# Strassen's seven products for the gate and up projections of a two-layer encoder in fp32

## The edit

Pairs 0 to 3 of a block stay as they were. For each of the other 18 the 1024 inputs are cut into two halves of four slices and the 512 tokens into two halves of 256, so that the pair is a product of 2x2 quarters (gate and up by input halves, input halves by token halves). Eight products of quarters become seven (Strassen in Winograd's form), each of 4 slices x 3 matmuls of 256 tokens. For this VectorE makes four sums of weight quarters per pair (S1 to S4) and, once per block, four sums of token quarters (T1 to T4, with `x_f` put together from hi and lo again); each sum is split into hi and lo. Some sums of products are made in PSUM, by accumulating onto a bank that holds an earlier product (`first=False`); for the others ScalarE copies a product to SBUF (`keep_*`) and VectorE adds it to a bank (`gate_1`, `up_1`, `up_2`). `hid` is now kept in fp32 alone and split into a ring of 8 slots (`t_hi`, `t_lo`) during the down projection, two passes per feature tile; these slots hold the token sums before.

The core of the diff; the semaphores' declarations, renumbered waits (`upto(t)` counts the tiles that are not in the 18 pairs) and the bodies that only split or copy are cut:

```diff
+PLAIN = 4
+SEVEN = FC - PLAIN
+HS, HW = S // 2, W_COLS // 2
+HID_RING = 8
+
+AT_T3, AT_T2, AT_T4, AT_T1 = 0, 1, 2, 3
+T_ORDER = [AT_T3, AT_T1, AT_T2, AT_T4]
...
@@ -160,9 +190,16 @@
 
 
     at["top"] = U
-    hid = sb("hid", [P, FC, 2, S], F32R)
-    hid_f = sb("hid_f", [P, FC, 2, S], F32, U)
+    hid = sb("hid", [P, FC, S])
+    t_hi = sb("t_hi", [P, HID_RING, S], F32R)
+    t_lo = sb("t_lo", [P, HID_RING, S], F32R)
+    up = sb("up", [P, 2, S])
+    m1 = sb("m1", [P, HS])
+    m7 = sb("m7", [P, HS])
+    u2 = sb("u2", [P, HS])
     end_f = at["top"]
+    x_f = sb("x_f", [P, DC, S], F32, at["hid"] + 4 * S * (FC - 2 * DC))
+    t_f = sb("t_f", [P, 4, DC // 2, HS], F32, at["hid"] + 4 * S * (FC - DC))
...
             def raw_free(t):
-                if raw_before(t) >= 0:
-                    sp.wait_ge(w_lo_ready, raw_before(t) + 1)
+                last = raw_before(t)
+                if last < 0:
+                    return
+                if pair_of_seven(last) is not None:
+                    f, c = pair_of_seven(last)
+                    sp.wait_ge(s4_ready, SEVEN * f + c + 1)
+                else:
+                    sp.wait_ge(w_lo_ready, upto(last))
 
...
+                def a_high(c):
+                    t = T + 2 * (PLAIN + c)
+                    act.wait_ge(raw_landed[t % 4], raw_count(t))
+                    if c > 0:
+                        act.wait_ge(p2_done, n0 + c)
                     else:
-                        hid_high(p // 2 - 1)
-                for k in range(FC - LAST_K):
+                        act.wait_ge(tiles_done, upto(T + 4))
+                    nc.scalar.copy(w_hi[:, 0, :], raw[:, t % 4, :]).then_inc(hi_a, 1)
+
...
+                def s4_high(c):
+                    act.wait_ge(s4_ready, n0 + c + 1)
+                    if c > 0:
+                        act.wait_ge(p3_done, n0 + c)
+                    nc.scalar.copy(w_hi[:, 2, 0:HW], work[:, 1, HW:]).then_inc(hi_4, 1)
+
...
+                def keep_p1(c):
+                    act.wait_ge(p1_done, n0 + c + 1)
+                    if n0 + c > 0:
+                        act.wait_ge(c11_ready, n0 + c)
+                    nc.scalar.copy(m1[:, :], ps[:, 3 * (c % 2), 0:HS]).then_inc(m1_ready, 1)
+
+                def keep_p7(c):
+                    act.wait_ge(p7_done, n0 + c + 1)
+                    if n0 + c > 0:
+                        act.wait_ge(c22_ready, n0 + c)
+                    nc.scalar.copy(m7[:, :], ps[:, 3 * (c % 2) + 1, 0:HS]).then_inc(m7_ready, 1)
+
+                def keep_p1_p6(c):
+                    act.wait_ge(p6_done, n0 + c + 1)
+                    if n0 + c > 0:
+                        act.wait_ge(c21_ready, n0 + c)
+                    nc.scalar.copy(u2[:, :], ps[:, 3 * (c % 2), 0:HS]).then_inc(u2_ready, 1)
+
+                def silu_11(c):
+                    act.wait_ge(c11_ready, n0 + c + 1)
+                    first = hid[:, PLAIN + c, 0:HS]
+                    nc.scalar.activation(first, first, ACT.Silu).then_inc(silu11, 1)
+
+                def silu_12(c):
+                    act.wait_ge(p3_done, n0 + c + 1)
+                    nc.scalar.activation(hid[:, PLAIN + c, HS:], ps[:, 3 * (c % 2), 0:HS], ACT.Silu).then_inc(silu_ready, 1)
+
...
+
+                split_hi(T + 4)
+                silu(0)
+                split_hi(T + 5)
+                token_sum_high(AT_T3)
+                split_hi(T + 6)
+                silu(1)
+                token_sum_high(AT_T1)
+                split_hi(T + 7)
+                token_sum_high(AT_T2)
+                token_sum_high(AT_T4)
+                a_high(0)
+                silu(2)
+                s_high(0)
+                a22_high(0)
+                silu(3)
+                s1_high(0)
+                for c in range(SEVEN - 1):
+                    keep_p1(c)
+                    a_high(c + 1)
+                    keep_p7(c)
+                    s_high(c + 1)
+                    keep_p1_p6(c)
+                    silu_11(c)
+                    if c > 0:
+                        silu_12(c - 1)
+                    s4_high(c)
+                    a22_high(c + 1)
+                    s1_high(c + 1)
+                c = SEVEN - 1
+                keep_p1(c)
+                split_hi(T_DN[f])
+                keep_p7(c)
+                hid_high(0)
+                keep_p1_p6(c)
+                split_hi(T_DN[f] + 1)
+                silu_11(c)
+                silu_12(c - 1)
...
 
             ffn(0)
             boundary(1)
 
 
-            act.wait_ge(tiles_done, T_KV + 1)
+            act.wait_ge(tiles_done, upto(T_KV))
...
+                def whole_x(half):
+                    dve.wait_ge(xlo_ready, 2 * TC * f + 2 * half + 2)
+                    tok = slice(HS * half, HS * half + HS)
+                    for ks in (slice(0, 4), slice(4, 8)):
+                        v.tensor_tensor(x_f[:, ks, tok], x_hi[:, ks, tok].bitcast(F32), x_lo[:, ks, tok].bitcast(F32),
+                                        ALU.add).then_inc(xf_ready, 1)
+
+                low, high = slice(0, DC // 2), slice(DC // 2, DC)
+                first, second = slice(0, HS), slice(HS, S)
+
+                def token_sum(i, a, b, made):
+
+                    if made:
+                        dve.wait_ge(t_ready, 4 * f + made)
+                    else:
+                        dve.wait_ge(xf_ready, 4 * f + 4)
+                    v.tensor_tensor(t_f[:, i, :, :], a, b, ALU.subtract).then_inc(t_ready, 1)
+
+                def token_sum_low(i):
+                    dve.wait_ge(thi_ready, 4 * f + T_ORDER.index(i) + 1)
+                    hi, lo = (x[:, 2 * i:2 * i + 2, :].rearrange("p a (b n) -> p (a b) n", n=HS) for x in (t_hi, t_lo))
+                    v.tensor_tensor(lo, t_f[:, i, :, :], hi.bitcast(F32), ALU.subtract).then_inc(tlo_ready, 1)
+
+                def tile_of(c, u):
+                    return T + 2 * (PLAIN + c) + u
+
+                def gate_w(c):
+                    return raw[:, tile_of(c, 0) % 4, :]
+
+                def up_w(c):
+                    return raw[:, tile_of(c, 1) % 4, :]
+
+                s3, s2 = work[:, 0, 0:HW], work[:, 0, HW:]
+                s1, s4 = work[:, 1, 0:HW], work[:, 1, HW:]
+
+                def weight_sums(c):
+                    for u in range(2):
+                        dve.wait_ge(raw_landed[tile_of(c, u) % 4], raw_count(tile_of(c, u)))
+                    if n0 + c > 0:
+                        dve.wait_ge(lo_s, n0 + c)
+                        dve.wait_ge(lo_1, n0 + c)
+                    v.tensor_tensor(s3, gate_w(c)[:, 0:HW], up_w(c)[:, 0:HW], ALU.subtract).then_inc(s3_ready, 1)
+                    v.tensor_tensor(s1, up_w(c)[:, 0:HW], up_w(c)[:, HW:], ALU.add).then_inc(s1_ready, 1)
+                    dve.wait_ge(s3_ready, n0 + c + 1)
+                    if n0 + c > 0:
+                        dve.wait_ge(s4_ready, n0 + c)
+                    v.tensor_tensor(s2, up_w(c)[:, HW:], s3, ALU.subtract).then_inc(s2_ready, 1)
+
+                def weight_sum_4(c):
+                    dve.wait_ge(s2_ready, n0 + c + 1)
+                    if n0 + c > 0:
+                        dve.wait_ge(lo_4, n0 + c)
+                    v.tensor_tensor(s4, gate_w(c)[:, HW:], s2, ALU.subtract).then_inc(s4_ready, 1)
+
+                def a_low(c):
+                    dve.wait_ge(hi_a, n0 + c + 1)
+                    v.tensor_tensor(w_lo[:, 0, :], gate_w(c), w_hi[:, 0, :].bitcast(F32), ALU.subtract).then_inc(lo_a, 1)
+
+                def s_low(c):
+                    dve.wait_ge(hi_s, n0 + c + 1)
+                    v.tensor_tensor(w_lo[:, 1, :], work[:, 0, :], w_hi[:, 1, :].bitcast(F32), ALU.subtract).then_inc(lo_s, 1)
...
+                def gate_1(c):
+                    dve.wait_ge(p2_done, n0 + c + 1)
+                    dve.wait_ge(m1_ready, n0 + c + 1)
+                    v.tensor_tensor(hid[:, PLAIN + c, 0:HS], ps[:, 3 * (c % 2) + 2, 0:HS], m1[:, :], ALU.add)\
+                        .then_inc(c11_ready, 1)
+
+                def up_1(c):
+                    dve.wait_ge(p4_done, n0 + c + 1)
+                    dve.wait_ge(u2_ready, n0 + c + 1)
+                    if c >= 2:
+                        dve.wait_ge(hid_ready, FC * f + PLAIN + c - 1)
+                    v.tensor_tensor(up[:, c % 2, 0:HS], ps[:, 3 * (c % 2) + 1, 0:HS], u2[:, :], ALU.add)\
+                        .then_inc(c21_ready, 1)
+
+                def up_2(c):
+                    dve.wait_ge(p5_done, n0 + c + 1)
+                    dve.wait_ge(m7_ready, n0 + c + 1)
+                    v.tensor_tensor(up[:, c % 2, HS:], ps[:, 3 * (c % 2), 0:HS], m7[:, :], ALU.add).then_inc(c22_ready, 1)
+
+                def gated_seven(c):
+                    dve.wait_ge(silu_ready, FC * f + PLAIN + c + 1)
+                    dve.wait_ge(c22_ready, n0 + c + 1)
+                    dve.wait_ge(c21_ready, n0 + c + 1)
+                    n = PLAIN + c
```

(320 more changed lines are left out.)

4 lines of the change are left out of this document (added).

## What the kernel has to compute

```python
def swiglu(h, w_gu, w_down):
    u = h @ w_gu
    return (jax.nn.silu(u[..., :D_FF]) * u[..., D_FF:]) @ w_down

f = swiglu(rmsnorm(h, ffn_pre[l]), ffn_w_gu[l], ffn_w_down[l])
h = h + rmsnorm(f, ffn_post[l])
```

## Baseline

| | |
|---|---|
| time before, median (lowest to highest) | 1142.85 us (1139.81 to 1142.98) |
| the profiled execution: its own time, its span | 1143.08 us, 1141.0 us |
| TensorE matmul (PE), busy | 1124.9 us, 99% |
| TensorE weight load (PEld), busy | 941.9 us, 83% |
| VectorE (DVE), busy | 558.3 us, 49% |
| ScalarE (ACT), busy | 450.9 us, 40% |
| mean granted TensorE clock | 0.995 of full speed |
| DMA | 106.97 MB, mean 94 GB/s |
| chain that ended last | PE 93%, DVE 4%, ACT 2% |

### Profiler output for the unedited kernel

One profiled execution on the slowest core, in us unless ns is written; L12 is line 12 of the kernel. 1 busy time (PEld: TensorE's weight loads), 2 busy tenths in 40 slices (PEclk: granted clock), 3 DMA queues, 4 the chain that ended last, 5 costly groups with the idle time before them and its releaser, 6 DMA issues.

```text
span 1141.0 us, 13497 instructions
## 1 busy us (share of the span) xinstructions
PE 1124.9 (99%) x5605; PEld 941.9 (83%) x5605; DVE 558.3 (49%) x733; ACT 450.9 (40%) x720; POOL 14.3 (1%) x34
## 2 busy tenths in 40 slices
PE   8999999999999999999999999999999999999998
PEld 7887787889888888888888888889888888888886
DVE  5888984783333333332237888456333333332224
ACT  6377565353323322321126676455323233222112
POOL 1000000000000000000020000000000000000000
PEclk9999999999999999999999999999999999999999
DMA  6332324324333333333333141123433333332311
GB/s 197 106 90 72 91 81 130 113 71 130 93 105 98 92 93 105 98 92 93 105 80 75 37 111 38 38 74 111 129 93 98 106 93 92 98 105 93 92 56 74
DMA packets 150941, 106.97 MB, mean 94 GB/s; under 512 B 23921, under 2 KB 140769, under 8 KB 150882
## 3 DMA queue, kind: packets, MB, share of 16 engines
q1 hardware_dynamic: 150882, 106.12, 31.6%
HBM read 104.01 MB, written 2.10 MB: 93 GB/s over the span
## 4 chain that ended last, share of the span: by engine, by line
PE 93%; DVE 4%; ACT 2%; DMA 0%; issue 0%; DVEq 0%; SPq 0%
PE ps L1170 20%; PE ps L1172 20%; PE ps L1171 20%; PE ps L1189 9%; PE ps L1193 9%; PE ps L1190 9%; PE ps L1342 1%; PE ps L1443 1%; PE ps L1470 1%; DVE w_lo L779 1%; ACT junk L484 1%; DVE work L969 1%; DVE h L971 1%; PE ps L1199 1%; DVE x_lo L790 1%; PE ps L1497 1%
## 5 line engine op out<-in xcount | busy, mean ns | idle before, releaser
L779 DVE TENSOR_TENSOR w_lo<-raw,w_hi 128x1024 fp32r<-128x1024 f32 x185 | 229.3, 1240 | 494.5 <-ACT w_hi L480 494.5
L1170 PE MATMUL ps<-x_hi,w_hi 128*128 128x512 f32 (+1 forms) x1096 | 406.1, 371 | 4.9 <-DVE w_lo L779 4.2
L1171 PE MATMUL ps<-x_lo,w_hi 128*128 128x512 f32 (+1 forms) x1096 | 402.6, 367 | 0.0
L1172 PE MATMUL ps<-x_hi,w_lo 128*128 128x512 f32 (+1 forms) x1096 | 402.5, 367 | 0.0
L480 ACT CAST w_hi<-raw 128x1024 fp32r<-128x1024 f32 x186 | 194.4, 1046 | 415.1 <-PE ps L1172 245.4
L1170 PEld LDWEIGHTS ps<-x_hi,w_hi 128*128 128x128 f32 x1096 | 208.2, 190 | 42.3 <-DVE w_lo L779 6.1
L1172 PEld LDWEIGHTS ps<-x_hi,w_lo 128*128 128x128 f32 x1096 | 208.1, 190 | 33.7
L1171 PEld LDWEIGHTS ps<-x_lo,w_hi 128*128 128x128 f32 x1096 | 208.2, 190 | 33.0
L1189 PE MATMUL ps<-w_hi,hid 128*128 128x512 f32 x352 | 137.3, 390 | 0.0
L1190 PE MATMUL ps<-w_lo,hid 128*128 128x512 f32 x352 | 137.0, 389 | 0.0
L1193 PE MATMUL ps<-w_hi,hid 128*128 128x512 f32 x352 | 109.0, 389 | 0.0
(11 more groups left out here) (162 smaller groups left out, 946.8 us busy)
## 6 DMA issues: line engine op xcount, KB each, us to landing
raw<-in_ffn_w_gu SPq DMA_DIRECT2D x88, 512.0 KB, 3.8
raw<-in_ffn_w_down SPq DMA_DIRECT2D x44, 512.0 KB, 3.6
raw<-in_a_w_in SPq DMA_DIRECT2D x24, 512.0 KB, 4.2
raw<-in_a_w_out SPq DMA_DIRECT2D x12, 512.0 KB, 3.7
raw<-in_b_w_q SPq DMA_DIRECT2D x16, 256.0 KB, 3.3
raw<-in_b_w_o SPq DMA_DIRECT2D x16, 256.0 KB, 3.9
h<-in_x SPq DMA_DIRECT2D x4, 512.0 KB, 5.5
result<-h SPq DMA_DIRECT2D x3, 512.0 KB, 2.6
```

What stands on the lines that cost most here:

```text
L779: v.tensor_tensor(w_lo[:, t % 4, :], raw[:, t % 4, :], w_hi[:, t % 4, :].bitcast(F32), ALU.subtract)\
L1170: nc.tensor.matmul(out_ps, hi_w, hi_x, start=first, stop=False)
L1171: nc.tensor.matmul(out_ps, hi_w, lo_x, start=False, stop=False)
L1172: return nc.tensor.matmul(out_ps, lo_w, hi_x, start=False, stop=final)
```

## Timing with the edit

The edit saved 2.6% of the run time.

The changed kernel takes 1112.03 us (median; 1111.23 to 1113.03), against 1142.91 us before: a ratio of 0.974, with a 95% interval of 0.9728 to 0.9752, 30.9 us less. The profiled execution took 1111.33 us with a span of 1109.5 us.

What follows compares the result with a forecast made beforehand. TensorE was taken to bound the stage: 0.80 us less per pair, 28.8 us less over 36 pairs, with 1 to 2 us given back, made 1115.5 us, between 1111 and 1133 us.

Steps and rivals of the forecast that it cites:

- TensorE bounds the stage: Gate and up stage: TensorE is busy without a gap, VectorE and ScalarE mostly wait, so the change gains what TensorE saves.
- A matmul of 256 tokens costs a little more than half of one of 512: Changed pairs: 0.120 us against 0.2267 us per matmul, so a pair takes 10.08 us, 0.80 us less.
- The helpers keep pace: Changed pairs: VectorE needs 9.1 us of 10.08, ScalarE about 6.0; token sums and second hi/lo pass fit elsewhere; no standing wait.
- The strongest way to the other side: Changed pairs: helpers set the pace, four open waits of some 0.7 us, 11.9 us per pair, 1179 us; chance of slower 0.12.
- 1 to 2 us given back at the change of stages: At the change of stages: 1 to 2 us of the saving is lost again.

## Looking back

### Why the prediction was right

The main cause, measured: in the feed-forward blocks TensorE sets the pace, and a pair of gate and up tiles went from 48 matmuls of 512 tokens at 0.2267 us (10.88 us) to 84 of 256 tokens at 0.120 us (10.08 us). Over 36 pairs that is 28.8 us, and the two blocks became 28.4 us shorter. The whole kernel became 30.9 us faster, 1112.03 us against a forecast of 1115.5 us. Nothing ties the 2.5 us beyond the blocks to the change (last point below); without them it would be 1114.5 us.

- **TensorE bounds the stage, and still does.** Right. In the changed kernel all 1500 matmuls from the first of the first block's 18 pairs to the last before its down projection started within 180.33 us, 0.1202 us each, at a granted clock of 1.00. The busy share, 100.00 us of 100, could not show this alone, as it also stood at 100% in a run in which VectorE set the pace.
- **A matmul of 256 tokens costs a little more than half of one of 512.** Right, and this is what is left of Strassen's eighth. Both parts were measured apart: with eight products, but run by halves of 256 tokens, the kernel took 1166.23 us against 1141.28 us before on the same chip, the blocks 22.8 us longer; dropping the eighth product then takes 51.2 us off the blocks. Of one eighth of 10.88 us, 1.36 us per pair, 0.8 us arrives.
- **The helpers keep pace.** Right, but the size was wrong. From the block's start to the first of the 18 pairs both kernels take 36.9 us, so the token sums fit there. From the first matmul of the down projection to the first block's end it was 133.6 us before and is 134.8 us after, of which 1.4 us are 12 matmuls of the last pair that now run there, so the second pass of splits fits too. In the pairs, the prediction summed VectorE's durations to 9.1 us per pair and called the engine near its limit. The durations after do sum to 9.2 us, but each record reaches about 0.08 us into the next, so the work takes 8.08 us from start to start. With two of the seven products cut short, so that TensorE needed only 7.93 us, pairs ran at VectorE's 8.08 us and the kernel at 1038.45 us. About 2.0 us per pair were free, not 1.0. VectorE spends them in three waits of 0.3 to 0.8 us per pair, which end with TensorE's products and ScalarE's copies; its split of the gate tile still begins 5.6 us ahead of that tile's first matmul.
- **The strongest way to the other side, helpers that set the pace, did not come about.** One more pass of VectorE over 128x1024 per pair, 41 us of work in all, left the time at 1112.95 us against 1112.03, and the blocks within 0.1 us. Two more filled VectorE to 10.35 us per pair and made each block 2.1 us longer, with the kernel at 1115.13 us in one execution.
- **1 to 2 us given back at the change of stages.** This step failed: 0.4 us is all that is missing from 28.8 us. In each block one product of the first pair waits, with 0.40 and 0.19 us between starts in place of 0.12 (rows below), a loss of 0.35 us; the rest of the blocks gives 0.3 us back.
- **The rest of the measured gain.** The medians differ by 30.9 us, 2.5 more than the blocks gave. In the two profiles 3.1 us lie in stretches whose work was not changed: 1.67 us before the first block and 1.43 us in attention. Runs of the changed kernel and of its variants show both sides: the first block's last transposes started at 255.03, 254.79 and 254.60 us in three of them and at 256.31 us in the one with one more pass, where the kernel before has 256.70 us; attention took 158.5 us in two and 160.0 us in the two others, as in the kernel before. With that one more pass, which cost the blocks nothing, the kernel was 28.3 us faster than the kernel before (1112.95 against 1141.28 us). So nothing ties the 2.5 us to the change.

The first pair of the first block in the changed kernel:

```profile
298.99 0.28 PE L1762 MATMUL ps<-t_hi,w_lo 128*128 128x256 f32 x1
299.39 0.36 PE L1758 MATMUL ps<-t_hi,w_hi 128*128 128x256 f32 x1
299.58 0.28 PE L1760 MATMUL ps<-t_lo,w_hi 128*128 128x256 f32 x1
```

The granted clock shows what moved in attention. Windows of the kernel before, then after, at the same place of the stage:

```profile
652.00:656.00 4.00, 4.00 (x25) 3.94 (x26) 3.93 (x7) 2.31 (x11) 0.00 (x0) 0.50 0.00 0
656.00:660.00 4.00, 4.00 (x23) 3.38 (x22) 3.55 (x9) 4.00 (x13) 0.00 (x0) 0.50 0.96 261
660.00:664.00 4.00, 4.00 (x19) 2.99 (x17) 3.85 (x8) 0.31 (x1) 0.00 (x0) 0.80 0.89 261
```

```profile
636.00:640.00 4.00, 4.00 (x27) 3.94 (x28) 3.93 (x7) 2.28 (x11) 0.00 (x0) 0.50 0.02 4
640.00:644.00 4.00, 4.00 (x23) 3.39 (x22) 3.55 (x9) 4.00 (x14) 0.00 (x0) 0.67 0.92 283
644.00:648.00 4.00, 4.00 (x24) 2.97 (x23) 3.90 (x9) 1.36 (x3) 0.00 (x0) 1.00 0.85 226
```

In both, TensorE had stood still for 1.08 us in the 4 us before, and then ran at the lower level, 0.50 of full speed (1.2 GHz). The full level (2.4 GHz) came back about 3 us earlier in the run after. With one more pass of VectorE the changed kernel shows 0.50, 0.50 and 0.77 in three such windows, nearly as the kernel before does, and its attention took 160.0 us. So this is not a gain to be credited to the seven products.

The Trainium skill, "TensorE: Matmul & The Clock Gate", section "Back-to-back issue gap", gives N / 2.4 + 2.5 ns as the gap of an isolated matmul at the full clock, 109 ns for 256 columns and 216 ns for 512. The trace has 120 and 227 ns, so this stream of fp32r products, each with a weight load of its own, pays about 11 ns more for each matmul. By these figures of the Trainium skill a pair would gain 48 x 0.216 - 84 x 0.109 = 1.2 us, an estimate that would have made 43 us; the measured 28.4 us decide.

### What to carry to other kernels

An algorithm that drops products gains only what its smaller matmuls leave: compare start-to-start distances at both sizes (here 0.2267 us at 512 columns and 0.120 at 256) before counting an eighth as won. Helper work on another engine is free as long as it fits, by that engine's start-to-start distances, into the pacing engine's time; these were shorter here than the durations (8.08 against 9.2 us). A pass that nothing reads, added once and then twice, measures how much room is left. Tell which engine sets the pace by the distance between its starts, not by a busy share of 100%. Compare stages between marks that both kernels share, so that jitter elsewhere is not booked as gain.

### What the runs showed of the hardware

- A VectorE pass over two fp32 inputs of 128x512 is 0.68 us long in the records, but the next one starts after 0.60 us; over 128x1024 it is 1.22 us and 1.13 us, over 128x256 from PSUM 0.42 us and 0.34 us. The Trainium skill, "VectorE: DVE Perf Modes", section "The TRN2 errata — SBUF-src ops pay a fixed extra latency per instruction", has (N + 151) / 0.96 ns for an fp32 addition of two tensors, by which 512 and 1024 columns make an estimated 691 and 1224 ns; the trace agrees for the durations. The same page of the Trainium skill says in its section "The DRAIN you can't avoid" that the next operation does not start until the pipe is empty, and that a next one that is not held starts earlier; the passes here did start 0.08 us before the record ahead of them ended.
- Weight loads of 128x128 show 100% beside matmuls of 256 columns: their records of 0.19 us overlap at a distance of 0.120 us. Whether they have a share in these 0.120 us, no run here separates. But fewer columns save next to nothing: in the attention of the kernel before, matmuls of 128 columns, each with a weight load of 128x128, start 0.112 us apart at a granted clock of 1.00 (15 in 1.68 us). So by these rows a second halving of the tokens would save 0.008 us per matmul and need twice as many matmuls; this is an estimate, as no run tried it.

```profile
736.33 0.27 PE L1493 MATMUL ps<-p_hi,v_hi 128*128 128x128 f32 x1
...
738.01 0.27 PE L1493 MATMUL ps<-p_hi,v_hi 128*128 128x128 f32 x1
```
